# Squares of x and the root of the scales moved inside the odd slots of a chunked RWKV-7 scan

## The diff under test

`squares(m)` for m of 2 and above stood at the end of even slots, the last work of ScalarE there. It now stands in the odd slot that follows, behind the four activations that write `k_mod` (L997) and ahead of the copies of `A` (L1008). `squares(1)` stays where it was. On VectorE four of the twelve ticks of an odd slot are skipped (they run only in the slots of the outputs, u >= 0), so the root begins with the tick behind `level_u(2)`; eight ticks are left, and the rest of the operations runs in the loop ahead of `level_u(8)`.

```diff
-            if s == -1:
-                squares(1)
+            if ("rs", s) in ring.at and s > first_slot + 1:
+                squares((s + 3) // 2)
...
-            if s % 2 == 0 and 2 <= m < blocks:
-                squares(m)
...
-            if s >= 0:
+            if u >= 0:
                 tick()
             if has_e:
                 ring.wait_filled(v, ("kk", s))
...
             hook(2)
-            tick()
+            if u >= 0:
+                tick()
...
             if has_c:
                 take_state(0)
-            tick()
+            if u >= 0:
+                tick()
             hook(3)
-            tick()
+            if u >= 0:
+                tick()
             level_u(2)
             tick()
```

## The computation

```python
h = rmsnorm(x, pre_g)                 # x: (4096, 1024)
p = h @ w_in                          # r, k, v, z_r, decay and rate inputs; u, gt, z_c
ps = token_shift(p[..., :N_SHIFT], mu_shift)
w_log = -softplus(-(w0 + tanh(wd) @ w_up)) - 0.5
decay = exp(-exp(w_log)); a = sigmoid(a0 + ad @ a_up)
kk = normalised(k * k_k per head);  k = k * (1 + (a - 1) * k_a)
o = wkv7_scan(r, decay, k, v, kk, a)  # 8 heads x 64, state 64 x 64
y_rwkv = (group_norm(o) + bonus) * silu(z_r)
y_conv = silu(layer_norm(causal_conv31(u * sigmoid(gt)))) * silu(z_c)
x = x + rmsnorm(concat(y_rwkv, y_conv) @ w_out, post_g)
```

## Where the time went without the edit

| | |
|---|---|
| median of 3 timed runs | 1311.11 us (1310.79 to 1311.9) |
| profiled execution | 1305.21 us, span 1303.4 us on the slowest core (1292.7 to 1303.4) |
| TensorE busy | 1204.0 us, 92% of the span |
| VectorE busy | 880.5 us, 68% |
| ScalarE busy | 719.6 us, 55% |
| GpSimd busy | 596.9 us, 46% |
| granted TensorE clock | 0.977 to 0.983 of full speed over the eight cores |

### Profiler output for the unedited kernel

One profiled execution on the slowest core, in us unless ns is written; L12 is line 12 of the kernel. 1 busy time (PEld: TensorE's weight loads), 2 busy tenths in 40 slices (PEclk: granted clock), 3 DMA queues, 4 the chain that ended last, 5 costly groups with the idle time before them and its releaser, 6 DMA issues.

```text
span 1303.4 us, 68619 instructions; the slowest of 8 cores (1292.7 to 1303.4 us)
## 1 busy us (share of the span) xinstructions
PE 1204.0 (92%) x30884; PEld 1064.2 (82%) x30884; DVE 880.5 (68%) x1983; ACT 719.6 (55%) x1685; POOL 596.9 (46%) x872
## 2 busy tenths in 40 slices
PE   4999989999999999999999998999999999998897
PEld 3988988888888888888888888888888888986653
DVE  4899676778686867676666665776665657666542
ACT  4333367566566565655666665657666566545231
POOL 2444265464646464545363645363636364444011
PEclk8999989999999999999999999999999999999899
DMA  6424311020102020202010201010202020241101
GB/s 193 166 104 140 121 66 68 4 69 4 68 4 69 4 69 4 68 4 68 4 68 5 68 5 68 5 68 5 69 4 101 4 69 12 60 133 52 35 28 39
DMA packets 18707, 71.36 MB, mean 55 GB/s; under 512 B 2032, under 2 KB 2160, under 8 KB 16368
## 3 DMA queue, kind: packets, MB, share of 16 engines
q1 hardware_dynamic: 18416, 66.97, 15.1%
HBM read 61.72 MB, written 5.24 MB: 51 GB/s over the span
## 4 chain that ended last, share of the span: by engine, by line
PE 69%; DVE 19%; issue 6%; ACT 5%; POOL 1%; DMA 1%; DVEq 0%; SPq 0%; ACTq 0%; POOLq 0%
PE b_acc L1701 26%; PE b_banks L548 7%; PE b_banks L1823 6%; PE b_banks L1838 5%; PE b_banks L1807 5%; DVE b_X_V L1562 4%; PE b_banks L1885 2%; PE b_banks L1909 2%; PE b_acc L1750 2%; PE b_banks L1923 2%; PE b_acc L1738 2%; PE b_banks L2025 1%; DVE b_A_Ak L1530 1%; PE b_banks L1851 1%; PE b_banks L1864 1%
## 5 line engine op out<-in xcount | busy, mean ns | idle before, releaser
L1701 PE MATMUL b_acc<-b_x_hi,b_w_hi 128*128 128x256 f32 x1152 | 336.1, 292 | 4.5 <-DVE b_raw L1372 2.5
L1701 PE MATMUL b_acc<-b_x_hi,b_w_lo 128*128 128x256 f32 x1152 | 336.2, 292 | 0.0
L1701 PE MATMUL b_acc<-b_x_lo,b_w_hi 128*128 128x256 f32 x1152 | 334.5, 293 | 0.8 <-issue 0.8
L914 ACT ACTIVATE b_keep<-b_raw,b_mu 128x256 f32<-128x256 f32 x144 | 73.2, 508 | 284.8 <-DVE b_raw L1372 283.7
L1701 PEld LDWEIGHTS b_acc<-b_x_hi,b_w_hi 128*128 128x128 f32 x1152 | 219.0, 190 | 8.6 <-DVE b_raw L1372 2.9
L1701 PEld LDWEIGHTS b_acc<-b_x_hi,b_w_lo 128*128 128x128 f32 x1152 | 219.0, 190 | 5.8 <-issue 1.4
L1701 PEld LDWEIGHTS b_acc<-b_x_lo,b_w_hi 128*128 128x128 f32 x1152 | 217.9, 190 | 6.2 <-issue 1.6
L1147 POOL COPY b_carry<-b_raw 128x1 f32<-128x1 f32 x144 | 35.3, 245 | 291.5 <-ACT b_raw L915 290.4
L1218 POOL TENSOR_TENSOR b_k_mod<-b_k_mod,b_mix 128x512 f32<-128x512 f32 x32 | 41.3, 1290 | 176.9 <-DVE b_log_W L1539 174.4
L1372 DVE TENSOR_TENSOR b_raw<-b_acc,b_rs 128x256 f32<-128x256 f32 x144 | 60.2, 418 | 76.2 <-PE b_acc L1701 74.8
L1823 PEld LDWEIGHTS b_banks<-b_U,b_L_T 32*32 32x32 f32 x8192 | 81.6, 106 | 31.1 <-DVE b_U L1593 9.3
(11 more groups left out here) (224 smaller groups left out, 2896.8 us busy)
## 6 DMA issues: line engine op xcount, KB each, us to landing
b_xT<-in_xT_seen SPq DMA_DIRECT2D x16, 1024.0 KB, 4.9
b_xT<-in_x_seen SPq DMA_DIRECT2D x15, 1024.0 KB, 5.3
a_w<-in_w_units SPq DMA_DIRECT2D x20, 512.0 KB, 5.2
b_mix<-in_w_prefix SPq DMA_DIRECT2D x8, 576.0 KB, 5.7
a_xT<-in_xT_own SPq DMA_DIRECT2D x4, 544.0 KB, 7.9
own_mix<-a_mix SPq DMA_DIRECT2D x8, 256.0 KB, 2.3
b_ow_conv<-in_w_out SPq DMA_DIRECT2D x2, 1024.0 KB, 5.4
b_ow_gated<-in_w_out SPq DMA_DIRECT2D x2, 1024.0 KB, 5.0
```

The lines of the kernel that those rows point to most:

```text
L914: act.activation(keep[:, g % 2], raw[:, g % 2], ACT.Copy, scale=mq[:, o:o + 1])
L1701: last = pe.matmul(pj[g % 2], w[:, o, kb], x[:, m % 2, kb], start=kb == 0 and n == first_term, stop=kb == KB - 1 and n == last_term)
```

## On the chip

Run time went up by 3.3%.

The change makes the kernel slower: 1355.28 us (median of 4 runs, 1352.91 to 1359.2) against 1311.51 us, a ratio of 1.0331 with a 95% interval of 1.0296 to 1.0366, or about 43 us.

The account below looks back on a forecast made before the run. The prediction took TensorE, nearly always busy, to bound the slots where the change acts. It summed 6 us lost on VectorE and 1 us gained at the tanh to +5 us, forecasting 1316 us, 8 times in 10 between 1306 and 1323 us.

Parts of the forecast that it names:

- TensorE bounds the slots: Odd slots: TensorE is nearly always busy, so a move counts only through its waits; net +5 us forecast.
- The squares then stand ahead of the copies of A and of B_K: ScalarE, odd slots: tanh gets the squares' 2.19 us head start, B_K copies stay put; 1 us gain likely, 3 at best.
- the gain at the tanh: TensorE's 2.2 us of tanh waits in 600 us; shortening them would mostly turn into longer waits for B_K.
- Four short operations join the burst: VectorE, odd slots, ahead of level_u(8): 0.7 us delay each time, partly taken by slack; 6 us in all.
- The strongest way to the other side: VectorE's early slot sets TensorE's pace, 0.4 us less waiting per odd slot: 1305 us; chance of over 0.2% faster 0.24.

## Looking back

### Why the prediction was wrong

It forecast 1316 us, slower, with a range of 1306 to 1323 us; the time is 1355.28 us. The direction was right, the size was not, by a factor of about nine.

**The main cause of the loss is TensorE's clock, which falls behind the waits that the change makes longer.** Those are the waits for U, the inverse that VectorE builds, and for B_K, the keys that ScalarE copies for the product of the state. Of the 44.9 us by which the mean span grew, 28.0 us are TensorE's busy time, longer for the same matmuls, and 16.9 us are idle time. The change adds 101.8 - 85.0 = 16.8 us of waits per core, but 64.9 - 26.3 = 38.6 us of lost clock (span times one minus the mean granted clock, mean of eight cores). The two add up to more than 44.9 us, because that loss counts half of every microsecond at the lower level, and TensorE lost less: some 77 us more at the lower level made its busy time 28.0 us longer. Only 2 us of the added loss fell on idle time. Before, none of the waits for B_K or U in odd slots was over 1 us and 4 of 92 waits between 0.5 and 1 us had a fall beside them; after, 87 of 102 waits over 1.3 us had one. That the longer wait brings the fall, and not what was moved, is shown by a kernel that moves nothing: eight idle copies, 0.88 us together, on ScalarE in fourteen odd slots brought most of the waits for B_K to about 1.49 us, the mean clock from 0.980 to 0.969, and the time to 1329.45 us, while four of them, with waits near 1.15 us, gave 1313.75 us. The length of a wait is not all that decides: in the kernel before, waits over 1.3 us for anything had a fall beside them in 32 of 33 cases in even slots, and in 5 of 15 in odd ones.

**"TensorE bounds the slots, so a move counts only where it shortens or lengthens one of its waits."** Right as far as it goes, but this is the step that failed most: every wait was priced at its own length. At that price the waits that were measured would have made some 17 us, not 5 and not 45. Nothing in the sum stood for the clock, though the profile before shows it. Its mean was 0.98, and the longest wait for U on the slowest core, 1.57 us, had four microseconds at a mean clock of 0.58 around and behind its end (row of TensorE's timeline, then the window, which reads like those above):

```profile
602.50 0.98 PE L1823 MATMUL b_banks<-b_U,b_L_T 32*32 32x16 f32 x64 [1.57 <-DVE b_U L1593]
```

```profile
602.00:606.00 4.00, 3.50 (x76) 3.47 (x77) 2.08 (x6) 2.09 (x4) 1.94 (x4) 0.58 0.80 266
```

The waits in the odd slots were already long enough that the added 0.8 to 0.9 us took many of them over 1.3 us, where most had a fall.

The Trainium skill, TensorE: Matmul & The Clock Gate, section What's actually happening, says of the clock that "the default state is throttled, and activity releases the throttle". By that rule the trace agrees: the windows stand at 1.00 while TensorE is fed, and at 0.50, its lower level of 1.2 GHz, during and behind a long wait, as with the squares moved alone. The same page of the Trainium skill, section HAM oscillation — how this bites in real kernels, prices a throttled stretch at half its length. The clock's loss worked out here from the granted clock is that same half: 38.6 us more loss stands for 77 us more at the lower level. The measured price is lower: TensorE's busy time grew by 28.0 us, 0.36 of those 77 us (with the squares moved alone 20.5 us of 53, with the eight idle copies 11.6 us of 29). The measurement decides; why it is under a half was not tried.

**"The squares then stand ahead of the copies of A and of B_K, which therefore stay where they are", priced at 1 us of gain.** Wrong. Before, the squares started while ScalarE would have been idle, waiting for TensorE's first product of the slot, so in the slot that was read 0.43 us of their 2.19 us cost nothing; inside the slot all of it is on the chain. The copies of B_K began 10.28 us behind the opening product instead of 9.75 us in the slots read, and 10.59 instead of 9.75 us in the median of all. The wait for them went from 0.73 us in the slot that was read before to 1.53 us, also because TensorE no longer waited 0.18 us for a tanh ahead of it. The waits for the tanhs that went came to some 4 us per core, while those for B_K grew from 6.1 to 19.7 us. So the gain at the tanh did turn into a longer wait at B_K, as was forecast, but into one three times as large, and it took the clock down with it. With the squares moved alone the kernel took 1338.01 us, 28 us more, of which only 7.3 us is added waiting.

**Four short operations join the burst ahead of the addition to U at level 8, priced at 0.7 us each time, of which some 6 us in all reach the end.** The mechanism was right and the direct price nearly so: TensorE's waits for U grew from 6.1 to 13.5 us per core, and in the slot shown from 0.53 to 1.46 us, with the four steps at 1.10 us. What was mis-sized is what follows, the clock. With the four ticks skipped alone the kernel took 1328.58 us, 17 us more.

**The strongest way to the other side**, that the early part of VectorE's slot sets the pace and the burst falls into slack, did not show: with the ticks skipped alone the time rose.

What stays open: eight idle copies with a wait for B_K near that of the moved squares, about 1.5 us, cost 19 us and not 28 us. Part of it is that with the squares moved alone 73 of these waits were over 1.3 us and 63 had a fall beside them, against 56 and 40 with the idle copies. The moved squares also removed the short wait ahead of it, made one or two waits per core longer than 2 us, and move the load of the next transposed x; which of these makes the rest was not tried. Nor is it settled why the changed kernel with its squares behind the copies of B_K, at 1336.48 us, stayed 8 us above the kernel with the ticks alone; the intervals of the two overlap.

### What to carry to other kernels

In a kernel whose TensorE is 92% busy, price a change of a wait by its length and also by the granted clock behind it: list the waits near the place of the change, see in the windows which of them have a slow stretch beside them, and treat one that would grow towards that length as costing several times its growth: here 5.9 us of added waits per core from eight idle copies came with 17.7 us of span. Moving work out of time in which an engine was idle anyway can lose much. The counts also suggest, though no run tried it at an equal sum, that one long wait costs more than two short ones, so that small operations spread between others are worth keeping spread.

### What the runs showed of the hardware

- In waits of TensorE from 1.3 to 2 us for B_K or U, the granted clock fell beside 187 of 236 (48 of 58 and 24 of 29 after the change, 50 of 60 with the squares alone, 25 of 33 with the ticks alone, 40 of 56 with eight copies); in the kernel before, beside 4 of the 92 between 0.5 and 1 us. At the start of none of the 236 was the clock already low. A delay of 0.88 us on ScalarE, fourteen times in a run, moved an eight-core kernel by 19 us.
- In the slots the clock moved between two levels: at the lower one a 128x256 projection matmul took 0.41 us in the timeline, at the upper one 0.28 us. The change added some 77 us per core at the lower level and 28.0 us of busy time, so a microsecond there cost about 0.36 us.
- Eight activations of 128x8 took 0.88 us together, 0.11 us each, though each lasted 0.19 us in the trace (and a single one of that size, the copy of W_end, 0.21 us): back to back they overlap by nearly half.
